# A dense up projection by seven block products in place of eight, in a two-block f32 model on one core

**Profiler page.** One profiled execution on the slowest core, in us unless ns is written; L12 is line 12 of the kernel. 1 busy time (PEld: TensorE's weight loads), 2 busy tenths in 40 slices (PEclk: granted clock), 3 DMA queues, 4 the chain that ended last, 5 costly groups with the idle time before them and its releaser, 6 DMA issues. The chain is left out here.

```text
span 2841.2 us, 73535 instructions
## 1 busy us (share of the span) xinstructions
PE 2646.2 (93%) x32426; PEld 2076.1 (73%) x32426; DVE 899.5 (32%) x2013; ACT 417.6 (15%) x1077; POOL 88.9 (3%) x138
## 2 busy tenths in 40 slices
PE   8979998988899999999998898989999999898998
PEld 4848857658899899899897445874888744545983
DVE  1120052112000000000001323663655676233777
ACT  2010001010000000000001211221222210131330
POOL 0000000000000000000000001220000000000000
PEclk9989999989999999999998899999999999999999
DMA  6973435529899999999993021001222244302441
GB/s 254 361 292 134 154 142 218 232 90 389 345 413 421 410 405 422 410 414 421 413 419 119 30 74 45 3 2 59 75 85 81 87 163 163 119 15 71 152 164 74
DMA packets 81695, 592.38 MB, mean 208 GB/s; under 512 B 9056, under 2 KB 9184, under 8 KB 10336
## 3 DMA queue, kind: packets, MB, share of 16 engines
q1 hardware_dynamic: 81360, 589.51, 52.3%
q10 hardware_dynamic: 144, 0.07, 0.0%
HBM read 588.50 MB, written 1.05 MB: 207 GB/s over the span
## 5 line engine op out<-in xcount | busy, mean ns | idle before, releaser
L1862 PE MATMUL ps<-arena,ring 128*64 128x80 f32 x14336 | 503.6, 233 | 33.3 <-issue 32.3
L1862 PEld LDWEIGHTS ps<-arena,ring 128*64 128x64 f32 x14336 | 499.1, 137 | 37.2 <-issue 35.9
L1126 PE MATMUL ps<-ring,arena 128*128 128x512 f32 x616 | 267.1, 593 | 2.8 <-DVE arena L1151 2.7
L1871 PE MATMUL ps<-arena,ring 128*64 128x80 f32 x7168 | 254.1, 233 | 11.9 <-issue 11.8
L1871 PEld LDWEIGHTS ps<-arena,ring 128*64 128x64 f32 x7168 | 250.1, 137 | 14.7 <-issue 14.4
L1126 PEld LDWEIGHTS ps<-ring,arena 128*128 128x128 f32 x616 | 116.4, 190 | 149.2 <-issue 146.4
L2001 DVE TENSOR_TENSOR arena<-arena,ps 128x80 f32<-128x80 f32 x224 | 53.2, 238 | 471.4 <-ACT arena L1981 471.4
L3222 PE MATMUL ps<-hT,ring 128*128 128x256 f32 (+1 forms) x1056 | 181.0, 328 | 4.1 <-ACT par L3349 2.1
L3222 PEld LDWEIGHTS ps<-hT,ring 128*128 128x128 f32 x1056 | 160.9, 191 | 18.9 <-DVE hT L479 2.2
L1981 ACT ACTIVATE arena<-ps 128x80 f32<-128x80 f32 x224 | 53.2, 238 | 754.5 <-PE ps L1862 754.4
L1010 PE MATMUL ps<-hT,ring 128*128 128x256 f32 (+1 forms) x736 | 152.7, 370 | 2.6 <-ACT hT L482 2.6
(11 more groups left out here) (526 smaller groups left out, 2911.0 us busy)
## 6 DMA issues: line engine op xcount, KB each, us to landing
ring<-in_stream SPq DMA_DIRECT2D x555, 1024.0 KB, 8.2
par<-in_params SPq DMA_DIRECT2D x1, 3397.0 KB, 16.5
h<-in_x SPq DMA_DIRECT2D x2, 512.0 KB, 4.4
cx<-in_ctx SPq DMA_DIRECT2D x2, 512.0 KB, 18.1
out<-h SPq DMA_DIRECT2D x4, 256.0 KB, 2.0
par<-in_params SPq DMA_DIRECT2D x1, 873.0 KB, 6.5
par<-in_params ACTq DMA_DIRECT2D x1, 68.0 KB, 4.1
```

What stands on the lines that cost most here:

```text
L1126: last = nc.tensor.matmul(ps[:, SEVEN[name], :], lhs, rhs, start=(i == 0), stop=(i == nk - 1))
L1862: last = nc.tensor.matmul(ps[m:m + 64, up_bank[j], half * P:half * P + CAP], w[:, k, half * P + m:half * P + m + 64], hTe[:, k, :], start= ...
L1871: last = nc.tensor.matmul(ps[m:m + 64, 6 + q // 4, (q % 4) * P:(q % 4) * P + CAP], w[:, j, q * P + m:q * P + m + 64], hid[:, 2 * d + j, :] ...
```

**Timings so far.**

| | us |
|---|---|
| time, median of 3 runs (2832.76 to 2843.11) | 2834.21 |
| span of the profiled execution | 2841.2 |
| PE matmul busy | 2646.2 (93%) |
| PE weight load busy | 2076.1 (73%) |
| VectorE busy | 899.5 (32%) |
| ScalarE busy | 417.6 (15%) |

**Reference program.**

```python
h = rms_norm(x, ffn_norm)                  # 256 x 1024
g = h @ ffn_w_gate                         # 1024 -> 2816
u = h @ ffn_w_up                           # 1024 -> 2816
x = x + (silu(g) * u) @ ffn_w_down         # 2816 -> 1024
```

**Change tried.**

`conv_feed_forward` is generalised into `up_by_seven`, with the convolution as an option, and moved ahead of the first block; the first block's up stage calls it without the convolution, and `feed_forward` goes. Per tile seven products of half the features (gate or up), half the tokens (128) and half the contraction (four k tiles) take the place of eight. The hidden features and the order of the weight stream stay the same. In the plain form ScalarE copies three partial results out, takes the Silu of the fourth on its way out and of the first half in place; VectorE makes four sums of token blocks once, four differences of weight blocks (128 x 512) for each tile, three sums with PSUM (128 x 128) and the final product (128 x 256). Buffers are laid out anew: the token sums use the room of `hT2`, which is written after the stage.

```diff
-        def feed_forward(nf, hid, sg, finish, ready):
...
-            def up(pe, f, parts):
-                w = ring[:, (t0 + f) % RING, :].rearrange("p (k n) -> p k n", k=KT)
-                b = BANKS_PLAIN[f % RING]
-                for tok in parts:
-                    for half in range(2):
-                        for k in range(KT):
-                            last = nc.tensor.matmul(ps[:, b, half * SEQ + tok.start:half * SEQ + tok.stop],
-                                                    w[:, k, half * P:half * P + P], hT[:, k, tok],
-                                                    start=(k == 0), stop=(k == KT - 1))
...
+        def up_by_seven(layer, ntok, finish, ready, rooms):
...
+            nf, half = F_FFN, ntok // 2
+            kh = KT // 2
+            conv = layer is not None
...
+            def product(bank, weight, tokens, fresh, end=True):
+                for k in range(kh):
+                    last = nc.tensor.matmul(ps[:, bank, 0:half], weight[:, k, :], tokens[:, k, :],
+                                            start=(fresh and k == 0), stop=(end and k == kh - 1), skip_group_check=True)
+                return last
...
+            def hidden(dve, f):
+                if not conv:
+                    dve.wait_ge(c12_made, made(f))
+                    dve.wait_ge(c22_made, made(f))
+                    dve.wait_ge(kept["c21"], made(f))
+                    dve.wait_ge(conv_silu, made(f))
+                    nc.vector.tensor_tensor(hid[:, f, :], gate_c[f % 2], up_c[f % 2], ALU.mult).then_inc(conv_hid, 1)
+                    return
...
+            def keep(act, f, name, product_, bank, dst, n, func=ACT.Copy):
+                act.wait_ge(halves_done[product_], made(f))
+                if f >= 2 and conv:
+                    act.wait_ge(conv_side, 2 * (v0 + f - 2) + n + 1)
+                elif f >= 2:
+                    act.wait_ge(conv_hid, made(f - 2))
+                nc.scalar.activation(dst, ps[:, bank, 0:half], func).then_inc(kept[name], 1)
...
+            def keep_c21(act, f):
+                keep(act, f, "c21", "at4", bank_a(f), gate_c[f % 2][:, second], 0,
+                     ACT.Copy if conv else ACT.Silu)
...
+            def silu(act, f):
+                if not conv:
+                    act.wait_ge(c11_made, made(f))
+                    g = gate_c[f % 2][:, first]
+                    nc.scalar.activation(g, g, ACT.Silu).then_inc(conv_silu, 1)
+                    return
...
+            @block.tensor
+            def _(pe):
+                for f in range(nf):
+                    if f == 0:
+                        s1t1(pe, 0)
+                        s2t2(pe, 0)
+                        s1t1(pe, 1)
+                    else:
+                        s2t2(pe, f)
+                        if f > 1:
+                            s1t1(pe, f)
+                    s3t3(pe, f)
+                    if 2 <= f + 1 < nf:
+                        aa(pe, f + 1)
+                    at4(pe, f)
+                    if 2 <= f + 1 < nf:
+                        ab(pe, f + 1)
+                    s4b(pe, f)
+
+            @block.scalar
+            def _(act):
+                for f in range(nf if not conv else 0):
+                    keep_u2(act, f)
+                    silu(act, f)
+                    keep_u3(act, f)
+                    if 2 <= f + 1 < nf:
+                        keep_u1(act, f + 1)
+                    keep_c21(act, f)
...
+            @block.vector
+            def _(dve):
+                token_pair(dve, pairs - 1)
+                weight_pair(dve, 1)
+                c11(dve, 1)
+                weight_end(dve, 1)
+                for f in range(nf if not conv else 0):
+                    if f:
+                        c12(dve, f - 1)
+                        if f + 1 < nf:
+                            weight_pair(dve, f + 1)
+                        hidden(dve, f - 1)
+                    c22(dve, f)
+                    if 2 <= f + 1 < nf:
+                        c11(dve, f + 1)
+                        weight_end(dve, f + 1)
...
         hid = take(F_FFN, SEQ)
-        sg = take(RING, SEQ)
         diag = take(4, P)
+        hT2 = take(KT, SEQ)
+        rooms = hid, arena[:, cur[0] - KT * SEQ:cur[0]], take(2048), [take(2 * SEQ) for _ in range(2)]
         finish, ready = out_stage(hT, KT, TT, lambda t: h[:, t, :], lambda t: [(hT, c("ffn0"), None)], diag)
-        feed_forward(F_FFN, hid, sg, finish, ready)
-
-
-        hT2 = take(KT, SEQ)
+        _, hidden_ready = up_by_seven(None, SEQ, finish, ready, rooms)
```

More of the change, by code:

```diff
@@ L992, in _ @@
                 e.wait_ge(rest_in, 16 * (1 + TT))
-        ffn_silu = sem("ffn_silu")
-        ffn_act = sem("ffn_act")
-        ffn_hid = Done(ffn_act, chain)
-        def feed_forward(nf, hid, sg, finish, ready):
-            t0 = tile_used.n
-            def up(pe, f, parts):
-                w = ring[:, (t0 + f) % RING, :].rearrange("p (k n) -> p k n", k=KT)
-                b = BANKS_PLAIN[f % RING]
-                for tok in parts:
-                    for half in range(2):
-                        for k in range(KT):
-                            last = nc.tensor.matmul(ps[:, b, half * SEQ + tok.start:half * SEQ + tok.stop],
-                                                    w[:, k, half * P:half * P + P], hT[:, k, tok],
-                                                    start=(k == 0), stop=(k == KT - 1))
[L1013 to L1057, removed]
@@ L1063, in hidden_of @@
             return wait
+        halves_done = {name: sem(f"half_{name}") for name in ("aa", "ab", "s1t1", "s2t2", "s3t3", "at4")}
+        kept = {name: sem(f"kept_{name}") for name in ("u1", "u2", "u3", "c21")}
+        weight_sums, weight_last, token_sums = sem("weight_sums"), sem("weight_last"), sem("token_sums")
+        c11_made, c22_made, c12_made = sem("c11_made"), sem("c22_made"), sem("c12_made")
+        conv_centre = sem("conv_centre")
+        conv_left = sem("conv_left")
+        conv_side = sem("conv_side")
@@ new lines, in build, with here, aa, ab @@
+        conv_silu = sem("conv_silu")
+        conv_hid = sem("conv_hid")
+        cc = {"n": 0, "pairs": 0, "conv": 0}
+        def up_by_seven(layer, ntok, finish, ready, rooms):
+            nf, half = F_FFN, ntok // 2
+            segs, ntt = ntok // SEQ, ntok // P
+            pairs = ntt // 2
+            kh = KT // 2
+            conv = layer is not None
+            hid, room_sums, room_weights, whole = rooms
+            if conv:
+                cg, cu = take(3, ntok), take(3, ntok)
+            sums = room_sums.rearrange("p (s k t) -> p s k t", s=4, k=kh)
+            s1, s2, s3, s4 = (sums[:, n, :, :] for n in range(4))
+            spare = [room_weights[:, 1024 * n:1024 * n + 1024].rearrange("p (s k n) -> p s k n", s=2, k=kh)
+                     for n in range(2)]
+            t1, t2 = ([x[:, n, :, :] for x in spare] for n in range(2))
+            gate_c, up_c = ([x[:, n * ntok:n * ntok + ntok] for x in whole] for n in range(2))
+            t0, c0, p0, v0 = tile_used.n, cc["n"], 4 * cc["pairs"], cc["conv"]
+            wofs = where["conv_ffn"][0] + (layer or 0) * 3 * 2 * nf
+            tap = lambda j, h_, f: par[:, wofs + (j * 2 + h_) * nf + f:wofs + (j * 2 + h_) * nf + f + 1]
+            seg = lambda x, a, b_: x.rearrange("p (s t) -> p s t", s=segs)[:, :, a:b_]
+            first, second = slice(0, half), slice(half, ntok)
+            low, high = slice(0, kh), slice(kh, KT)
+            left, right = slice(0, P), slice(P, 2 * P)
+            bank_a, bank_b, bank_c = (lambda f: f % 2), (lambda f: 2 + f % 2), (lambda f: 4 + f % 2)
+            tile = lambda f: ring[:, (t0 + f) % RING, :].rearrange("p (k n) -> p k n", k=KT)
+            made = lambda f: c0 + f + 1
+            def here(eng, f):
+                eng.wait_ge(landed[(t0 + f) % RING], 16 * ((t0 + f) // RING + 1))
+            def product(bank, weight, tokens, fresh, end=True):
[3 more added lines that the diff above has]
+                return last
+            def aa(pe, f):
+                here(pe, f)
+                if f < 2:
+                    claim(pe, bank_a(f))
+                else:
+                    pe.wait_ge(kept["c21"], made(f - 2))
+                product(bank_a(f), tile(f)[:, low, left], hT[:, low, first], True).then_inc(halves_done["aa"], 1)
+            def ab(pe, f):
+                if f < 2:
+                    claim(pe, bank_b(f))
+                else:
+                    pe.wait_ge(c11_made, made(f - 2))
+                product(bank_b(f), tile(f)[:, high, left], hT[:, high, first], True).then_inc(halves_done["ab"], 1)
+            def s1t1(pe, f):
+                if f < 2:
+                    claim(pe, bank_c(f))
+                    pe.wait_ge(token_sums, p0 + 4 * (pairs - 1) + 1)
+                else:
+                    pe.wait_ge(c12_made, made(f - 2))
+                pe.wait_ge(weight_sums, 3 * (c0 + f) + 1)
```

(205 more changed lines are left out.)

245 lines of the change are left out of this document (removed).

**Outcome.** New time over old: 0.995, so faster.

| | before | after |
|---|---|---|
| median of 6 runs, us | 2837.5 (2832.76 to 2843.11) | 2825.08 (2817.92 to 2830.83) |
| ratio, 95% interval | | 0.995 (0.9936 to 0.9964) |
| profiled span, us | 2841.2 | 2821.3 |
| VectorE busy, us | 899.5 | 974.6 |
| ScalarE busy, us | 417.6 | 438.0 |

The account below looks back on a forecast made before the run. TensorE was taken to bound the plain up stage: 22 x 6.22 us of tiles plus 7.4 us of ends is 144.3 against 155.3 us, 11 us less, all on the path; kernel 2823.5 us, range 2815 to 2832.

Parts of the forecast that it names:

- Price of a record: Plain up stage: one 128-token product costs 0.111 us, as in the last conv stage, so 56 cost 6.2 us.
- The stall that was expected to go: Last conv stage: TensorE waits 0.5 us per tile for ScalarE's copy; expected to be absent from the plain up stage.
- the first of the two reasons named: Plain up stage: it has no taps, so no centre tap holds up ScalarE's copy and the 0.5 us stall goes.
- The other reason: Plain up stage: VectorE has about half as much to do as in the conv stage, so the stall goes.
- The ends of the stage: Start and end of the plain up stage: 7.4 us beyond its 22 tiles, kept whole from the last conv stage.
- Nothing later absorbs it: After the plain up stage: all 11 us saved are on the path, and nothing later has a reason to absorb them.
- Within 0.5%: Whole kernel: time stays within 0.5% of before, chance 0.78; faster by more 0.16, slower by more 0.06.

**Why the prediction was right, and which term was off.**

**The cause.** The stage is bound by TensorE's matmul records, and the change lowers their sum: 56 records of 128 tokens at 0.1116 us take the place of 32 of 256 tokens at 0.216 us, 6.25 us for a tile in place of 6.91. The stage went from 155.6 to 145.7 us, and this 9.9 us is the gain that the traces show. With one product made twice in every second tile the stage took 155.4 us again, and the kernel 0.9986 of the time before (0.997 to 1.0002): give the records back and the stage's gain is gone. With two more differences in each tile VectorE was busier by 1.28 us and the tile stayed at 6.26 us, so the sums that the seven products need are hidden in the tiles.

**Price of a record: right.** The last convolution stage gave 0.111 us for a record, 6.2 us for a tile; measured 6.25. Seven products in place of eight would give 7/8 if a record cost half for half the tokens. It costs a little more than half, 2 x 0.1116 = 0.223 against 0.216 us, so the tile came to 0.905 of the old one and not 0.875. The Trainium skill, "TensorE: Matmul & The Clock Gate", section "Back-to-back issue gap", gives a matmul's isolated gap as its columns over the clock plus a small fixed part; the trace agrees as far as such a fixed part goes, with 0.007 us lost for each pair of short records.

**The stall that was expected to go: right, and for the first of the two reasons named.** In the convolution stage each tile lost 0.5 us where TensorE waited for ScalarE's second copy, queued behind the centre tap, and the prediction dropped that because the plain stage has no tap. No tile of the steady part waits. With the tap issued behind the copy, and the same work on VectorE, the convolution's own tile went from 6.71 to 6.25 us and its stage from the changed kernel's 156.0 to 146.9. The other reason, about half as much work for VectorE, was overstated and not needed: VectorE was busy for 84.4 us of the plain stage and for 118.1 of the convolution stage in the kernel before, 0.71 of it.

**The ends of the stage: the term that was off.** The prediction carried 7.4 us over from the convolution stage; the trace has 145.7 - 22 x 6.25 = 8.2. The old stage spent 155.6 - 22 x 6.91 = 3.6 there, so of 14.5 us saved in the tiles 4.6 go back. The trace shows most of these 4.6 us. 0.9 are a longer idle time ahead of the second part of the stage, 2.20 us where it was 1.32: TensorE can't start the sums' products before the second token tile is turned and VectorE has added token blocks. 1.3 are three waits for copies out of PSUM (0.56, 0.37 and 0.37 us). About 1.7 are the granted clock, an estimate: its mean was 0.72 over the 6.15 us behind that idle time, and 0.28 of 6.15 is 1.7. The same stretch ran at 1.00 in the convolution stage taken as the model. In one run of the kernel with the second tile's weight differences made early the clock stayed at 1.00 there, the stretch took 4.38 us and the stage 143.9; that leaves 6.4 us for the ends. So the term came within 0.8 us of the measured one because two errors partly cancel: without the lower clock it was 1.0 us too high, and the lower clock, which the prediction did not count, added 1.8.

**Nothing later absorbs it: right to about 1 us.** The medians moved by 12.4 us, the ratio's interval reaches from 10 to 18 us, and the stage accounts for 9.9. The last convolution stage gives some of it back: it took 155.1 us in three profiles of the kernel before, and 156.0 in the changed kernel, where the start of its second part ran at a mean clock of 0.72 in place of 1.00. The profiles of the two kernels differed by 19.9 us in span, but three profiles of the unchanged kernel differ by 12.8 among themselves with the up stage at 155.6 us in each. Without the up stage, those three spans have a mean of 2680.4 us, and four others, of the changed kernel, of the one with a product made twice, with two more differences in each tile and with the second tile's differences made early, have one of 2678.2. The medians of the first three of these are lower than the kernel before by 2.5, 4.2 and 4.0 us more than their up stages explain. Whether that much was gained outside the stage stays open: the intervals of the ratios are 8 to 9 us wide, and of the two stretches that differ most outside it, at different granted clocks, neither is shorter in every profile with the new stage than in every profile of the kernel before.

**Forecast and time.** 2823.5 us was predicted, from a median of 2834.2 over three runs; 2825.08 was measured, and 2837.5 for the kernel before over six. That forecast and time lie 1.6 us apart is partly luck: the forecast gain was 10.7 us (155.3 less 144.3 is 11.0, so the sum was written 0.3 us short), the stage gave 9.9, the medians 12.4, and the time before rose by 3.3. Within 0.5% was called likeliest, and the ratio of 0.995 sits on that border, with an interval to both sides of it.

**What to carry to other kernels.**

Price a change of product shape by the spacing of its records in a stage that already runs them, and take that stage's fixed cost at both ends as a term of its own: here it ate a third of what the tiles saved. Where several engines serve a chain of partial results in one PSUM bank, look at what stands ahead of the copy in its engine's queue; moving one activation of the convolution behind it was worth 9.2 us to a stage of 156. Before explaining a difference in spans, measure the changed stage by itself and profile the kernel before again, to see how far the unchanged rest moves alone.

**What the runs showed of the hardware.**

The granted clock was below full for parts of stretches that no edit touched, and by amounts that differ from run to run. The stretch behind the experts ran at a mean of 0.79 to 0.90 and took 65.9 to 59.8 us, on the whole longer where the clock was lower, in the same instructions. At the start of the new up stage TensorE idled for 2.20 us, and the mean over the 6 us behind that was 0.72 in the changed kernel, with one product made twice and with the convolution's tap moved, 0.55 with two more weight differences in each tile, and 1.00 with the second tile's differences made early. The old stage idled for 1.32 us there and kept 1.00 in all three of its profiles. Behind 2.57 us of idle time in the last convolution stage the clock kept 1.00 in the three profiles of the kernel before and had a mean of 0.72 or 0.73 in all five with the new up stage; no run shows why. A mean between the two levels (1.2 and 2.4 GHz) is read here as part of the stretch at the lower one. The Trainium skill, "TensorE: Matmul & The Clock Gate", section "What's actually happening", says that the number of matmuls run at the lower clock at a kernel's start differs from run to run of the same kernel; the three profiles of the kernel before agree for a stretch in its middle, with 0.79, 0.88 and 0.87.
